# A decoder layer with two attention mixers on eight cores: first weight units in places of their own, small transfers later, own tokens copied by ScalarE, fewer zero matmuls

## Chip, cores and metric

The kernel runs on the 8 cores of one Trainium2 chip. Every core computes 128 of the 1024 tokens and needs no other core. The metric is the device time in microseconds of one launch, that is, of the slowest core; given is the median of several executions.

## What is computed

A post-norm decoder layer in float32 on x (1 x 1024 x 1024), with two causal mixers side by side and a squared-ReLU MLP:

```python
q_a, kc, vc, ks, vs, kw, vw, g_a, q_b, k_b, v_b, gate_a, gate_b = split(u @ w_in)
o_a = nsa_attention(q_a, kc, vc, ks, vs, kw, vw, g_a, ...)   # compressed + selected + window of 512
o_b = banded_attention(q_b, k_b, v_b, slopes, 128, sinks)    # window of 128, with sinks
merged = sigmoid(gate_a) * (o_a @ w_branch_a) + sigmoid(gate_b) * (o_b @ w_branch_b)
h = layer_norm(alpha * x + merged @ w_out)
out = layer_norm(alpha * h + square(relu(h @ w_up)) @ w_down)
```

The compressed branch needs keys kc and values vc of all 1024 tokens, summed in blocks of 32 tokens with a position term (pos) and put through a small MLP. The x of a core is rotated so that its own 128 tokens are the last ones (OWN = 896).

## The kernel before

**Three products for one.** Every float32 operand is split into a high part in fp32r, written by ScalarE (`activation Copy`), and a low part, value minus high, written by VectorE (`tensor_tensor subtract`). TensorE multiplies high x high, high x low and low x high. x becomes `xh` (L767) and `xl` (L1018), a weight unit becomes `w_hi` (L731) and `w_lo` (L967; it overwrites the raw weights in their place). So each slice goes DMA, ScalarE, VectorE, TensorE.

**Units and rings.** All weights come in units of up to 1 MB (`UNITS`): kv0 to kv3 (256 KB: two tiles of 128 rows for kc and vc), kb (512 KB), q0 to q3 (1 MB each), v0, v1, cmp_w1_0 to 3, kw, ks, gates, branch, out, up, down. Raw units live in the places of `RAW_RING`. A unit takes the usable place whose last holder is oldest; before SP loads it, SP waits on `unit_done` until TensorE has finished that holder (L611 on). Five places of 8 KB per partition are usable from the first unit on. kv0 to kv3 and kb take them, and so q0 waits for kv0, q1 for kv1, q2 for kv2, q3 for kv3 and v0 for kb. SP's queue is in order: a waiting load holds all the later ones.

**The first stage.** x arrives in nine parts (`X_PARTS`): slice 0 (128 features x 1024 tokens) in two halves of 512 tokens, slices 1 to 7 whole (512 KB each). SP issues kv0, the two halves, slice 1, kv1, slices 2 and 3, kv2, 4 and 5, kv3, 6 and 7, kb, then the rest (L623 to L632). ScalarE and VectorE go in the same order, then kb, q0 to q3 (L763 to L769; L1014 to L1030). TensorE multiplies each part as it comes (L1306 to L1328, matmuls at L1323): 6 matmuls of 512 columns for a half, 12 for a slice. Ahead of them it runs 11 matmuls on zeros (`stay_warm`, L1300), and 6 more behind each of the two halves:

```python
            if part < 2:
                stay_warm(6)
```

Then come kb, and q0 to q3 and the values (L1275).

**VectorE behind the first stage.** Behind the low part of kb VectorE waits for the sinks and the query number (both from GpSimd's transfers), writes `sink_neg` (L1022) and `seen` (L1024), splits q0 and q1, then forms the blocks of kc from TensorE's banks (`cx_raw`, L1003, four instructions, which need `pos_t`, another small transfer, and all of kv3), then q2, q3, v0, the keys of the small window, v1, the blocks of vc, and so on.

**GpSimd** starts with four small DMAs (`pos_t`, `w2`, `sink_row`, `query`: L655 to L658, 0.22 MB), writes the identity matrix and the zero edges, waits for the last `xl`, and copies the own tokens' `xh` and `xl` to `xoh` and `xol` (L672, L673), which the gates' products use much later.

From the attention part on, the order on each engine comes from a planner (`attention_order`); it is not touched, nor is anything behind v1.

Of the kernel before, what the change touches and what calls it, by code (L numbers as in the profile page):

```python
# [21 lines left out]
F32 = mybir.dt.float32  # L22
# [5 lines left out]
P = 128  # L28
SEQ = 1024
# [30 lines left out]
QUARTERS = [slice(q, q + QUARTER) for q in range(0, D_MODEL, QUARTER)]  # L60


X_PARTS = [(0, slice(0, HALF)), (0, slice(HALF, SEQ))] + [(k, slice(0, SEQ)) for k in range(1, KT)]

KVW = KV * HEAD_DIM
COL_QA = 0
# [33 lines left out]
LAST = len(UNITS) - 1  # L100
QUERIES_AT = 194
WINDOW_KEYS_AT, TURNS_AT = 147, 77
RAW_RING = ([(3 + 8 * i, 0, LAST) for i in range(5)] + [(67, INPUT_READ + 6, LAST), (WINDOW_KEYS_AT, U["out0"], LAST)]
            + [(107, U["out1"], LAST), (115, U["out2"], LAST), (QUERIES_AT, U["out3"], LAST)]
            + [(TURNS_AT + 16 * i, U["up3"], LAST) for i in range(2)] + [(177, U["up3"], LAST)])
HI_RING = ([(43 + 8 * i, 0, LAST, 0) for i in range(3)] + [(169 + 8 * i, 0, U["q3"], 0) for i in range(2)]
           + [(186, LATE + 2, LAST, LATE)] + [(at, U["up0"], LAST, U["out0"]) for at in (123, 139)])

# [175 lines left out]
def layer(nc, x_t, x_own, key_token, query_token, weights, cmp_w2, cmp_pos, sinks, ln, out):  # L284
# [7 lines left out]
    def sem(name):  # L292
        return ctx.enter_context(nc.semaphore(name))
# [22 lines left out]
    def raw_slot(name, at, dt=F32):  # L316

        if at in (TURNS_AT, TURNS_AT + 16):
            return sb(name, at, [P, 4, 2, HALF], dt)[:, :, 0, :]
        return sb(name, at, [P, UNIT], dt)  # L320

    w_raw = [raw_slot(f"w_raw{i}", at) for i, (at, _, _) in enumerate(RAW_RING)]
    w_lo = [raw_slot(f"w_lo{i}", at, F32R) for i, (at, _, _) in enumerate(RAW_RING)]
    w_hi = [sb(f"w_hi{i}", at, [P, UNIT], F32R) for i, (at, _, _, _) in enumerate(HI_RING)]


# [278 lines left out]
    @block.sync  # L605
    def _(sp):
        def load_unit(n):
            if RAW_BEFORE[n] is not None:

                sp.wait_ge(unit_done, RAW_BEFORE[n] + 1)  # L610
            elif RAW_RING[RAW_SLOT[n]][0] == WINDOW_KEYS_AT:  # L611
                sp.wait_ge(scores_done, len(PARTS))
            elif RAW_RING[RAW_SLOT[n]][0] == QUERIES_AT:
                sp.wait_ge(scores_done, len(PARTS))
            elif RAW_RING[RAW_SLOT[n]][0] in (107, 115):
                sp.wait_ge(probs_turned, ATT[5]["block0"])
            elif n >= LATE:
                sp.wait_ge(values_done, BLOCKS)
            elif n > INPUT_READ:

                sp.wait_ge(unit_done, INPUT_READ + 1)
                sp.wait_ge(own_copied, 2)
            source = weights[n].rearrange("p t (h c) -> p (t h) c", c=HALF) if n >= U["up0"] else weights[n]  # L623
            sp.dma_start(unit(w_raw, RAW_SLOT, n), source).then_inc(w_loaded[RAW_SLOT[n]], 16)


        for part, (k, cols) in enumerate(X_PARTS):
            if part == 0 or (k % 2 == 0 and k > 0):
# [23 lines left out]

    @block.gpsimd
    def _(pool):
        pool.dma_start(pos_t[:, :, :], cmp_pos).then_inc(pos_in, 16)  # L655
        pool.dma_start(w2[:, :, :], cmp_w2).then_inc(w2_in, 16)
        pool.dma_start(sink_row[:, :], sinks.partition_broadcast(P)).then_inc(sinks_in, 16)
        pool.dma_start(query[:, :], query_token).then_inc(query_in, 16)  # L658
        pool.memset(ident[:, :], 0.0).then_inc(ident_step, 1)
        pool.wait_ge(ident_step, 1)  # L660
        pool.affine_select(out=ident[:, :], in_=ident[:, :], pattern=[[-1, P]], compare_op=ALU.not_equal,
# [6 lines left out]
            pool.memset(blocks[:, :, :, CB - 1:CB], 0.0).then_inc(edge_ready, 1)  # L668


        pool.wait_ge(xl_ready, len(X_PARTS))
        pool.tensor_copy(xoh[:, :, :], xh[:, :, OWN:SEQ]).then_inc(own_copied, 1)  # L672
        pool.tensor_copy(xol[:, :, :], xl[:, :, OWN:SEQ]).then_inc(own_copied, 1)  # L673


        pool.wait_ge(q_turned, 2)
        pool.dma_start(t_slc[:, :], key_token.partition_broadcast(P)).then_inc(key_in, 16)
# [39 lines left out]
    def _(act):  # L717
# [3 lines left out]
                split_half(n, half)  # L721

        def split_half(n, half):
            act.wait_ge(w_loaded[RAW_SLOT[n]], 16 * (RAW_USE[n] + 1))
            done_before = HI_RING[HI_SLOT[n]][3]
            if HI_BEFORE[n] is not None:
                act.wait_ge(unit_done, HI_BEFORE[n] + 1)
            elif done_before:
                act.wait_ge(unit_done, done_before)
            tiles = halves_of(n)[half]  # L730
            act.activation(hi_of(n)[:, tiles], unit(w_raw, RAW_SLOT, n)[:, tiles], ACT.Copy).then_inc(w_hi_ready, 1)  # L731
# [29 lines left out]


        for part, (k, cols) in enumerate(X_PARTS):  # L763
            if part == 0 or (k % 2 == 0 and k > 0):
                split(U["kv0"] + k // 2)
            act.wait_ge(x_loaded[part], 16)
            act.activation(xh[:, k, cols], x_raw[:, k, cols], ACT.Copy).then_inc(xh_ready, 1)  # L767
        for name in ("kb", "q0", "q1", "q2", "q3"):
            split(U[name])  # L769
        act.wait_ge(unit_done, U["kb"] + 1)  # L770
        keys_high("swa", KB_BANK)
# [186 lines left out]
    def _(dve):  # L958
# [53 lines left out]

        dve.memset(idle[:, :], 0.0).then_inc(idle_ready, 1)
        for part, (k, cols) in enumerate(X_PARTS):  # L1014
            if part == 0 or (k % 2 == 0 and k > 0):
                split(U["kv0"] + k // 2)
            dve.wait_ge(xh_ready, part + 1)
            dve.tensor_tensor(xl[:, k, cols], x_raw[:, k, cols], xh[:, k, cols], ALU.subtract).then_inc(xl_ready, 1)  # L1018
# [251 lines left out]
    def _(pe):  # L1270
# [29 lines left out]
                pe.matmul(ps[:, IDLE_BANK, :], idle[:, 0:P], idle[:, :], start=True, stop=True)  # L1300

        pe.wait_ge(idle_ready, 1)
        stay_warm(11)


        for part, (k, cols) in enumerate(X_PARTS):  # L1306
            n, t = U["kv0"] + k // 2, k % 2
            edges = [slice(c, c + HALF) for c in range(cols.start, cols.stop, HALF)]
            for kind, bank in enumerate((KC_BANK, VC_BANK)):
# [3 lines left out]
                for hi_w, hi_x in ((True, True), (False, True), (True, False)):  # L1313
# [479 lines left out]
```

## Time and profile before

| what | value |
|---|---|
| median of 3 runs | 303.26 us (303.13 to 303.33) |
| the profiled execution's own time | 302.99 us |
| its span, slowest core (7) | 301.2 us |
| spans of all cores | 297.8 to 301.2 us |
| TensorE busy | 286.7 us (95% of the span) |
| VectorE busy | 254.8 us (85%) |
| ScalarE busy | 215.1 us (71%) |
| GpSimd busy | 45.6 us (15%) |
| HBM read | 70.57 MB |

PE is TensorE (PEld its weight loads), DVE VectorE, ACT ScalarE, POOL GpSimd, SP SyncE. The span goes from the first to the last instruction of a core. A time stands for one execution; the profile shows each core of it by itself, and the slowest core makes the time. A busy share near 100% on TensorE says that it had an instruction in flight, not that nothing could be moved ahead of it.

### The profile page before, as it was taken

What the parts mean: (1) busy time and instruction counts of PE and PEld (TensorE: products, weight loads), DVE (VectorE), ACT (ScalarE), POOL (GpSimd) and SP (SyncE); (2) the same over time, 40 slices, a digit from 0 to 9 for tenths busy, and PEclk for the clock granted to TensorE, in tenths of its full rate; (3) what the DMA queues carried; (4) which work ended last, traced back from release to release, by engine and by line L of the source; (5) the groups of instructions that cost most, each with busy time, mean ns of one, the idle gap of its engine ahead of it and who ended that gap; (6) DMA issues with size and microseconds to landing.
All of it is one profiled execution on the core that took longest, in us unless ns stands there. A gap on an engine that the chain in (4) does not pass through costs nothing.

```text
span 301.2 us, 4162 instructions; the slowest of 8 cores (297.8 to 301.2 us)
## 1 busy us (share of the span) xinstructions
PE 286.7 (95%) x1478; PEld 236.5 (79%) x1478; DVE 254.8 (85%) x377; ACT 215.1 (71%) x333; POOL 45.6 (15%) x55
## 2 busy tenths in 40 slices
PE   8879999999999999899999999989999999999990
PEld 3458889999998887688888776757788888888880
DVE  2378999997986789999996999899989889889495
ACT  3376559556679598979799993818968879879520
POOL 4003000054011410893353000000000000000000
PEclk9979999999999999999999999999999999999997
DMA  6998489325783078403746999999999999999001
GB/s 192 263 336 283 153 320 317 134 70 196 223 282 139 0 257 302 143 0 141 261 157 222 293 330 339 343 344 346 345 338 307 322 338 344 348 329 347 2 2 70
DMA packets 14949, 71.37 MB, mean 237 GB/s; under 512 B 1424, under 2 KB 1696, under 8 KB 8528
## 3 DMA queue, kind: packets, MB, share of 16 engines
q1 hardware_dynamic: 14480, 70.23, 68.9%
q0 software_dynamic: 304, 0.74, 1.1%
q8 instruction: 12, 0.20, 0.3%
q10 hardware_dynamic: 144, 0.13, 0.1%
q14 instruction: 9, 0.07, 0.1%
HBM read 70.57 MB, written 0.52 MB: 236 GB/s over the span
## 4 chain that ended last, share of the span: by engine, by line
PE 78%; DVE 13%; DMA 4%; ACT 1%; issue 1%; SPq 1%; POOL 1%; DVEq 0%
PE ps L1275 44%; PE ps L1689 13%; PE ps L1323 6%; DVE w_lo L967 4%; DMA x_raw<-x_t 4%; PE ps L1476 3%; PE ps L1463 3%; PE ps L1448 2%; PE ps L1589 2%; DVE pt_lo L1110 2%; DVE p_wc L1094 2%; PE ps L1670 1%; DVE k_slc L975 1%; PE ps L1439 1%; ACT k_slc L738 1%
## 5 line engine op out<-in xcount | busy, mean ns | idle before, releaser
L967 DVE TENSOR_TENSOR w_lo<-w_raw,w_hi 128x1024 fp32r<-128x1024 f32 (+3 forms) x126 | 138.3, 1143 | 12.4 <-ACT w_hi L731 11.7
L731 ACT ACTIVATE w_hi<-w_raw 128x1024 fp32r<-128x1024 f32 (+3 forms) x126 | 117.2, 984 | 14.1 <-DMA w_raw<-w_q 8.0
L1275 PE MATMUL ps<-w_hi,turned_hi 128*128 128x512 f32 (+1 forms) x68 | 26.5, 390 | 0.0
L1275 PE MATMUL ps<-w_hi,turned_lo 128*128 128x512 f32 (+1 forms) x68 | 25.7, 379 | 0.0
L1275 PE MATMUL ps<-w_lo,turned_hi 128*128 128x512 f32 (+1 forms) x68 | 25.7, 377 | 0.0
L1110 DVE TENSOR_TENSOR pt_lo<-ps,pt_hi 128x512 fp32r<-128x512 f32 (+1 forms) x32 | 21.2, 685 | 2.8 <-ACT pt_hi L831 2.6
L831 ACT ACTIVATE pt_hi<-ps 128x512 fp32r<-128x512 f32 (+1 forms) x32 | 18.1, 595 | 1.9 <-PE ps L1463 1.7
L1275 PE MATMUL ps<-w_hi,xh 128*128 128x256 f32 (+3 forms) x56 | 18.6, 333 | 0.0
L1275 PE MATMUL ps<-w_hi,xl 128*128 128x256 f32 (+3 forms) x56 | 18.5, 331 | 0.0
L1275 PE MATMUL ps<-w_lo,xh 128*128 128x256 f32 (+3 forms) x56 | 18.5, 330 | 0.0
L1689 PE MATMUL ps<-w_hi,u_hi 128*128 128x512 f32 x56 | 17.5, 393 | 0.6 <-DVE u_lo L1245 0.6
L1018 DVE TENSOR_TENSOR xl<-x_raw,xh 128x1024 fp32r<-128x1024 f32 (+1 forms) x9 | 10.0, 1107 | 9.2 <-ACT xh L767 9.1
L1689 PE MATMUL ps<-w_lo,u_hi 128*128 128x512 f32 x56 | 17.3, 390 | 0.0
L1689 PE MATMUL ps<-w_hi,u_lo 128*128 128x512 f32 x56 | 17.2, 389 | 0.0
L708 POOL TENSOR_SCALAR p_wc<-p_wc,row_s,gate 128x640 f32<-128x640 f32 (+1 forms) x16 | 15.8, 1001 | 6.1 <-DVE row_s L1105 6.1
L767 ACT ACTIVATE xh<-x_raw 128x1024 fp32r<-128x1024 f32 (+1 forms) x9 | 8.7, 965 | 9.1 <-DMA x_raw<-x_t 9.0
L1275 PE MATMUL ps<-xh,w_hi 128*128 128x320 f32 (+3 forms) x48 | 14.9, 336 | 0.0
L1275 PE MATMUL ps<-xh,w_lo 128*128 128x320 f32 (+3 forms) x48 | 14.8, 336 | 0.0
L1275 PE MATMUL ps<-xl,w_hi 128*128 128x320 f32 (+3 forms) x48 | 14.8, 336 | 0.0
L1275 PEld LDWEIGHTS ps<-w_hi,turned_lo 128*128 128x128 f32 x68 | 12.8, 188 | 2.5
L1275 PEld LDWEIGHTS ps<-w_lo,turned_hi 128*128 128x128 f32 x68 | 12.8, 189 | 2.2
L1275 PEld LDWEIGHTS ps<-w_hi,turned_hi 128*128 128x128 f32 x68 | 12.8, 188 | 2.2
(207 smaller groups left out, 665.6 us busy)
## 6 DMA issues: line engine op xcount, KB each, us to landing
w_raw<-w_up SPq DMA_DIRECT2D x16, 1024.0 KB, 20.0
w_raw<-w_down SPq DMA_DIRECT2D x16, 1024.0 KB, 21.3
w_raw<-w_gate SPq DMA_DIRECT2D x8, 1024.0 KB, 7.3
w_raw<-w_q SPq DMA_DIRECT2D x4, 1024.0 KB, 6.2
w_raw<-w_cmp_w SPq DMA_DIRECT2D x4, 1024.0 KB, 7.2
w_raw<-w_branch SPq DMA_DIRECT2D x4, 1024.0 KB, 5.4
w_raw<-w_out SPq DMA_DIRECT2D x4, 1024.0 KB, 13.8
x_raw<-x_t SPq DMA_DIRECT2D x7, 512.0 KB, 13.5
```

The costliest lines, as they stand in the source:

```text
L708: pool.tensor_scalar(row, row, row_s[:, c:c + 1], 1.0 if what == "swa" else gate[:, column:column + 1], ALU.mult, ALU.mult).then_inc(probs ...
L731: act.activation(hi_of(n)[:, tiles], unit(w_raw, RAW_SLOT, n)[:, tiles], ACT.Copy).then_inc(w_hi_ready, 1)
L767: act.activation(xh[:, k, cols], x_raw[:, k, cols], ACT.Copy).then_inc(xh_ready, 1)
L831: act.activation(pt_hi[t % PT_RING][0:rows, :, :], ps[0:rows, T_BANKS[t % 2], :].rearrange("p (r q) -> p r q", r=R), ACT.Copy).then_inc(pt ...
L967: dve.tensor_tensor(lo_of(n)[:, tiles], unit(w_raw, RAW_SLOT, n)[:, tiles], hi_of(n)[:, tiles], ALU.subtract).then_inc(w_lo_ready, 1)
L1018: dve.tensor_tensor(xl[:, k, cols], x_raw[:, k, cols], xh[:, k, cols], ALU.subtract).then_inc(xl_ready, 1)
L1110: dve.tensor_tensor(pt_lo[t % PT_RING][0:rows, :, :], ps[0:rows, T_BANKS[t % 2], :].rearrange("p (r q) -> p r q", r=R), pt_hi[t % PT_RING] ...
L1275: done = pe.matmul(to, stat, moving[columns], start=first and n == 0, stop=last and n == 2)
L1323: done = pe.matmul(to, (hi_of if hi_w else lo_of)(n)[:, t, columns], (xh if hi_x else xl)[:, k, c], start=k == 0 and hi_w and hi_x, stop=k ...
L1463: done = pe.transpose(ps[0:rows, T_BANKS[t % 2], r * P:(r + 1) * P], probs(u)[:, r, at:at + rows], ident[:, :])
L1476: done = pe.matmul(ps[:, OUT_BANK, :], value_block(u, i)[0:rows], pt[t % PT_RING][0:rows, :, :].rearrange("p r q -> p (r q)"), start=first ...
L1689: done = pe.matmul(ps[:, SUM_BANK[half], :], stat[:, f, :], down_columns(part, n, t, cols), start=j == 0 and f == 0 and i == 0, stop=half ...
```

## The change

Five edits at the start of the program, none behind v1.

- kv0 to kv3 and kb get places of their own (`FIRST_AT`: 147 to 155, free at that time, sized to what they hold). The five large places are usable from q0 on, so q0 to q3 and v0 are loaded without a wait (`LOADED_FIRST`).
- kv0 is loaded as two tiles of 128 rows, the second between x's second half and slice 1; ScalarE and VectorE split it in that order too.
- GpSimd's four small DMAs move behind its memsets, and behind the fourth `xh` (both halves, slices 1 and 2).
- ScalarE, not GpSimd, copies the own tokens, between kb and q0, once the last `xl` is there.
- TensorE runs 10 zero matmuls at the start instead of 11, and none behind the half tiles.

```diff
+HALVED = 1
-X_PARTS = [(0, slice(0, HALF)), (0, slice(HALF, SEQ))] + [(k, slice(0, SEQ)) for k in range(1, KT)]
+X_PARTS = ([(k, slice(half * HALF, (half + 1) * HALF)) for k in range(HALVED) for half in range(2)]
+           + [(k, slice(0, SEQ)) for k in range(HALVED, KT)])
...
+LOADED_FIRST = U["q0"] + 5
...
-RAW_RING = ([(3 + 8 * i, 0, LAST) for i in range(5)] + [(67, INPUT_READ + 6, LAST), (WINDOW_KEYS_AT, U["out0"], LAST)]
+FIRST_AT = {147 + 2 * i: 2 * P * 2 for i in range(KT // 2)} | {155: KT * P}
+RAW_RING = ([(3 + 8 * i, U["q0"], LAST) for i in range(5)] + [(67, INPUT_READ + 6, LAST), (WINDOW_KEYS_AT, U["out0"], LAST)]
...
+            + [(at, n, n) for n, at in enumerate(FIRST_AT)])
...
@@ SP
+            elif n < LOADED_FIRST:
+                pass
...
-            if part == 0 or (k % 2 == 0 and k > 0):
+            if part == 0:
+                sp.dma_start(raw_of(U["kv0"])[:, 0, :], weights[U["kv0"]][:, 0, :]).then_inc(first_tile_in, 16)
+            elif k == 1 and cols.start == 0:
+                sp.dma_start(raw_of(U["kv0"])[:, 1, :], weights[U["kv0"]][:, 1, :]).then_inc(w_loaded[RAW_SLOT[U["kv0"]]], 16)
+            elif k % 2 == 0 and k > 0 and cols.start == 0:
                 load_unit(U["kv0"] + k // 2)
...
@@ GpSimd
-        pool.dma_start(pos_t[:, :, :], cmp_pos).then_inc(pos_in, 16)
-        pool.dma_start(w2[:, :, :], cmp_w2).then_inc(w2_in, 16)
-        pool.dma_start(sink_row[:, :], sinks.partition_broadcast(P)).then_inc(sinks_in, 16)
-        pool.dma_start(query[:, :], query_token).then_inc(query_in, 16)
...
-        pool.wait_ge(xl_ready, len(X_PARTS))
-        pool.tensor_copy(xoh[:, :, :], xh[:, :, OWN:SEQ]).then_inc(own_copied, 1)
-        pool.tensor_copy(xol[:, :, :], xl[:, :, OWN:SEQ]).then_inc(own_copied, 1)
-
+        pool.wait_ge(xh_ready, HALVED + 3)
+        pool.dma_start(pos_t[:, :, :], cmp_pos).then_inc(pos_in, 16)
+        pool.dma_start(w2[:, :, :], cmp_w2).then_inc(w2_in, 16)
+        pool.dma_start(sink_row[:, :], sinks.partition_broadcast(P)).then_inc(sinks_in, 16)
+        pool.dma_start(query[:, :], query_token).then_inc(query_in, 16)
...
@@ ScalarE
-        for name in ("kb", "q0", "q1", "q2", "q3"):
+        split(U["kb"])
+        act.wait_ge(xl_ready, len(X_PARTS))
+        act.activation(xoh[:, :, :], xh[:, :, OWN:SEQ], ACT.Copy).then_inc(own_copied, 1)
+        act.activation(xol[:, :, :], xl[:, :, OWN:SEQ], ACT.Copy).then_inc(own_copied, 1)
+        for name in ("q0", "q1", "q2", "q3"):
             split(U[name])
...
@@ TensorE
-        stay_warm(11)
+        stay_warm(10)
...
-            if t == 1:
+            if t == 1 and cols.stop == SEQ:
                 done.then_inc(unit_done, 1)
-            if part < 2:
-                stay_warm(6)
```

How the order moves, at the two places that the prediction speaks of. First SyncE from kb's load on; `w_raw_71` and `w_raw_84` are kb's place before and now, and `unit_done` is the wait for TensorE. Before:

```order
10 L624 DMA w_raw_71<-w_kb 128x1024
11 L624 DMA w_raw_67<-w_q 128x2048 [waits unit_done]
12 L624 DMA w_raw_68<-w_q 128x2048 [waits unit_done]
13 L624 DMA w_raw_69<-w_q 128x2048 [waits unit_done]
14 L624 DMA w_raw_70<-w_q 128x2048 [waits unit_done]
15 L624 DMA w_raw_71<-w_v 128x1632 [waits unit_done]
16 L624 DMA w_raw_67<-w_v 128x1632 [waits unit_done]
```

Now:

```order
11 L637 DMA w_raw_84<-w_kb 128x1024
12 L637 DMA w_raw_67<-w_q 128x2048
13 L637 DMA w_raw_68<-w_q 128x2048
14 L637 DMA w_raw_69<-w_q 128x2048
15 L637 DMA w_raw_70<-w_q 128x2048
16 L637 DMA w_raw_71<-w_v 128x1632
17 L637 DMA w_raw_67<-w_v 128x1632 [waits unit_done]
```

The same loads stand in the same order; the first wait is now v1's.

Second ScalarE from x's last slices (L767, now L786) to q1; the two halves of a unit are one row. Before:

```order
10 L767 ACTIVATE xh<-x_raw 128x1024 x2
11 L731 ACTIVATE w_hi_97<-w_raw_71 128x512 x2
12 L731 ACTIVATE w_hi_93<-w_raw_67 128x1024 x2
13 L731 ACTIVATE w_hi_94<-w_raw_68 128x1024 x2
14 L731 ACTIVATE w_hi_95<-w_raw_69 128x1024 x2
```

Now:

```order
11 L786 ACTIVATE xh<-x_raw 128x1024 x2
12 L748 ACTIVATE w_hi_107<-w_raw_84 128x512 x2
13 L789 ACTIVATE xoh<-xh 128x1024
14 L790 ACTIVATE xol<-xl 128x1024
15 L748 ACTIVATE w_hi_103<-w_raw_67 128x1024 x2
16 L748 ACTIVATE w_hi_104<-w_raw_68 128x1024 x2
17 L748 ACTIVATE w_hi_105<-w_raw_69 128x1024 x2
```

The two copies stand ahead of q0, and all that follows in ScalarE's queue is behind them.

## Rows read from the trace of the kernel before

**Rows 1.** Cores of the profiled execution: span and mean granted TensorE clock.

```profile
core 0: 299.6 us, clock 0.995
core 1: 298.4 us, clock 0.995
...
core 3: 300.3 us, clock 0.992
...
core 7: 301.2 us, clock 0.988
```

**Rows 2.** Chain of waits, core 7: start us, us, what.

```profile
3.06 12.44 DMA x_raw<-x_t
...
16.73 18.38 PE ps L1323 x72
```

**Rows 3.** Chain of waits, core 3.

```profile
20.61 11.21 DMA w_raw<-w_q
...
32.94 1.01 DVE w_lo L967
...
35.30 1.11 DVE cx_raw L1003
...
66.02 7.62 PE ps L1275 x48
```

**Rows 4.** Chain of waits, core 1.

```profile
33.46 1.11 DVE cx_raw L1003
```

**Rows 5.** Chain of waits, core 0.

```profile
24.67 1.07 ACT xh L767
...
26.99 2.04 DVE w_lo L967 x2
...
34.56 1.11 DVE cx_raw L1003
```

**Rows 6.** Timeline of GpSimd, core 0: start us, us, instruction, idle before.

```profile
27.06 1.43 POOL L672 CAST xoh<-xh 128x1024 fp32r<-128x1024 f32 x1 [22.53 <-DVE xl L1018]
```

**Rows 7.** DMA queues and issues of core 7, 0 to 12 us: KB each, landing us.

```profile
q0 software_dynamic: 160, 0.22, 13.3%
...
x_raw<-x_t SPq DMA_DIRECT2D x7, 512.0 KB, 13.5
...
query<-query_token POOLq DMA_DIRECT2D x1, 0.5 KB, 8.8
```

**Rows 8.** Windows of core 3, 0 to 15 us: sum; last, clock, DMA share, GB/s.

```profile
0.00:5.00 5.00, 3.82 (x10) 1.35 (x11) 1.11 (x3) 2.01 (x3) 3.22 (x13) 1.00 0.55 123
5.00:10.00 5.00, 4.50 (x18) 2.05 (x17) 1.38 (x2) 1.26 (x2) 0.00 (x0) 1.00 0.95 274
10.00:15.00 5.00, 5.00 (x23) 3.52 (x24) 3.12 (x4) 3.28 (x5) 0.00 (x0) 1.00 0.97 310
```

**Rows 9.** The same window of core 7, 5 to 10 us.

```profile
5.00:10.00 5.00, 4.57 (x19) 2.32 (x18) 1.18 (x2) 1.29 (x2) 0.00 (x0) 1.00 0.82 253
```

**Rows 10.** Windows of core 7, 18 to 22 us (first number after the stretch: TensorE busy).

```profile
18.00:20.00 2.00, 2.00 (x5) 1.61 (x6) 2.00 (x4) 1.54 (x3) 0.00 (x0) 0.50 0.94 319
20.00:22.00 2.00, 2.00 (x7) 1.56 (x7) 1.36 (x2) 1.46 (x3) 0.00 (x0) 0.71 1.04 339
```

**Rows 11.** Timeline of ScalarE, core 3: the last xh, kb, q0, q1.

```profile
23.90 1.06 ACT L767 ACTIVATE xh<-x_raw 128x1024 fp32r<-128x1024 f32 x1 [1.94 <-DMA x_raw<-x_t]
25.15 1.15 ACT L731 ACTIVATE w_hi<-w_raw 128x512 fp32r<-128x512 f32 x2 [0.19 <-DMA w_raw<-w_kb]
28.53 2.01 ACT L731 ACTIVATE w_hi<-w_raw 128x1024 fp32r<-128x1024 f32 x2 [2.23 <-DMA w_raw<-w_q]
31.85 2.01 ACT L731 ACTIVATE w_hi<-w_raw 128x1024 fp32r<-128x1024 f32 x2 [1.31 <-DMA w_raw<-w_q]
```

**Rows 12.** Timeline of core 7: zeros behind the second half tile; ScalarE at q3.

```profile
10.14 1.47 PE L1300 MATMUL ps<-idle 128*128 128x512 bf16 x6
...
41.05 2.01 ACT L731 ACTIVATE w_hi<-w_raw 128x1024 fp32r<-128x1024 f32 x2 [4.47 <-DMA w_raw<-w_q]
```

**Rows 13.** Timeline of TensorE, core 3: the first matmul of q2's unit.

```profile
41.44 0.50 PE L1275 MATMUL ps<-w_hi,xh 128*128 128x512 f32 x1 [1.64 <-DVE w_lo L967]
```

More of the change, by code:

```diff
@@ L102 @@
 WINDOW_KEYS_AT, TURNS_AT = 147, 77
-RAW_RING = ([(3 + 8 * i, 0, LAST) for i in range(5)] + [(67, INPUT_READ + 6, LAST), (WINDOW_KEYS_AT, U["out0"], LAST)]
+FIRST_AT = {147 + 2 * i: 2 * P * 2 for i in range(KT // 2)} | {155: KT * P}
+RAW_RING = ([(3 + 8 * i, U["q0"], LAST) for i in range(5)] + [(67, INPUT_READ + 6, LAST), (WINDOW_KEYS_AT, U["out0"], LAST)]
             + [(107, U["out1"], LAST), (115, U["out2"], LAST), (QUERIES_AT, U["out3"], LAST)]
-            + [(TURNS_AT + 16 * i, U["up3"], LAST) for i in range(2)] + [(177, U["up3"], LAST)])
+            + [(TURNS_AT + 16 * i, U["up3"], LAST) for i in range(2)] + [(177, U["up3"], LAST)]
+            + [(at, n, n) for n, at in enumerate(FIRST_AT)])
 HI_RING = ([(43 + 8 * i, 0, LAST, 0) for i in range(3)] + [(169 + 8 * i, 0, U["q3"], 0) for i in range(2)]
@@ L320, in raw_slot, with raw_place @@
         return sb(name, at, [P, UNIT], dt)
-    w_raw = [raw_slot(f"w_raw{i}", at) for i, (at, _, _) in enumerate(RAW_RING)]
-    w_lo = [raw_slot(f"w_lo{i}", at, F32R) for i, (at, _, _) in enumerate(RAW_RING)]
+    def raw_place(name, i, dt=F32):
+        at, first, last = RAW_RING[i]
+        return sb(name, at, [P, FIRST_AT[at]], dt) if first == last else raw_slot(name, at, dt)
+    w_raw = [raw_place(f"w_raw{i}", i) for i in range(len(RAW_RING))]
+    w_lo = [raw_place(f"w_lo{i}", i, F32R) for i in range(len(RAW_RING))]
     w_hi = [sb(f"w_hi{i}", at, [P, UNIT], F32R) for i, (at, _, _, _) in enumerate(HI_RING)]
@@ L723, in split_half @@
         def split_half(n, half):
-            act.wait_ge(w_loaded[RAW_SLOT[n]], 16 * (RAW_USE[n] + 1))
+            if n == U["kv0"] and half == 0:
+                act.wait_ge(first_tile_in, 16)
+            else:
+                act.wait_ge(w_loaded[RAW_SLOT[n]], 16 * (RAW_USE[n] + 1))
             done_before = HI_RING[HI_SLOT[n]][3]
@@ L763, in _ @@
         for part, (k, cols) in enumerate(X_PARTS):
-            if part == 0 or (k % 2 == 0 and k > 0):
+            if k < 2 and cols.start == 0:
+                split_half(U["kv0"], k)
+            elif k % 2 == 0 and cols.start == 0:
                 split(U["kv0"] + k // 2)
@@ L1014, in _ @@
         for part, (k, cols) in enumerate(X_PARTS):
-            if part == 0 or (k % 2 == 0 and k > 0):
+            if k < 2 and cols.start == 0:
+                split_half(U["kv0"], k)
+            elif k % 2 == 0 and cols.start == 0:
                 split(U["kv0"] + k // 2)
```

1 line of the change is left out of this document (added).

## The prediction

> **What bounds the kernel now.** Read first the spans of the cores: the time is that of the slowest, core 7 with 301.2 us, while cores 0, 3 and 1 end at 299.6, 300.3 and 298.4 [rows 1]. The profiled execution took 302.99 us, 1.8 more than its longest span; the median of the three runs is 303.26, so 2.06 us lie on top of a span of 301.2. A measurement of this kernel tells about 0.2% (0.6 us) from no change.
>
> Then read the chain of waits, of core 7 and of cores that are not the last, over the first 66 us. They differ. On core 7 the third slice of x (asked for at 3.06) lands only after 12.44 us; TensorE resumes at 16.73 and has no pause in the kv stage from there, 18.38 us [rows 2]. On core 3 TensorE isn't the chain. Unit q1 is asked for when unit kv1 is finished (20.61), lands 11.21 us later, goes through ScalarE, and from 32.94 VectorE never rests: both halves of q1, the first cx_raw at 35.30, and so on until TensorE takes the chain back at 66.02 [rows 3]. Core 1 has the same chain with cx_raw at 33.46, 1.84 us earlier, and ends 1.9 us earlier [rows 1, 4]. So **what a core has lost by cx_raw it carries to its end**: the end less the start of cx_raw is 298.4 - 33.46 = 264.9 us on core 1 and 300.3 - 35.30 = 265.0 on core 3. Core 0 is a third case: cx_raw at 34.56, again 265.0 before its end, on a chain through the last slice of x (ScalarE at 24.67) and the low part of kb, 2.04 us for two halves [rows 5]. GpSimd copies the own tokens beside it from 27.06 on [rows 6].
>
> What is read from this: three paths can decide when cx_raw starts. (A) q1's landing: on core 3 cx_raw comes 35.30 - 31.82 = 3.5 us after it [rows 3]. (B) the queues of ScalarE and VectorE behind the last slice of x. (C) TensorE's end of kv3, which on core 7 is 16.73 + 18.38 = 35.1. The change touches all three.
>
> **Small transfers later.** In the first 12 us GpSimd's queue (q0) takes 13.3% of the DMA engines' time, 1.6 us of each, for 0.22 MB [rows 7]. Between 5 and 10 us the engines are busy for 0.95 of the time on core 3 and 0.82 on core 7, and move 274 and 253 GB/s [rows 8, 9], where core 7 reaches 339 at 20 us [rows 10]. Issued behind the fourth converted slice, the small transfers no longer stand between x's first slices. But they still come before q1 has landed, so their 1.6 us return; only idle share is won: 0.05 x 5 and 0.03 x 5 are 0.4 us on core 3, 0.18 x 5 is 0.9 on core 7. I take **0.7 us**, the middle, for everything that lands after. The lower end is 0. The upper end is full speed: core 3 moved (123 + 274 + 310) x 5 = 3535 KB in 15 us [rows 8], where 12.7 us from its first packets (about 2.3) at 339 would have moved 4305, 2.3 us more. For the third slice the gain is larger, up to 1.6 + 0.7, and that is what core 7 needs.
>
> **Small places.** q0 to q3 and v0 no longer wait for TensorE to finish a kv unit. For q1 this is worth nothing beyond the 0.7: on core 3 ScalarE begins q1 3.3 us after q0 (28.53, 31.85 [rows 11]), and 1.05 MB in 3.3 us is 318 GB/s, so q1 came as fast as the engines can bring it. It is worth something for q3, which on core 7 left ScalarE idle for 4.47 us [rows 12].
>
> **ScalarE copies.** Two more activations of 128x1024, like xh's 1.07 us [rows 5], in a row 2.0 as the two halves of q0 [rows 11], between kb and q0. Path B, from the start T of ScalarE's last xh: to the end of kb 2.4 (23.90 to 26.30 [rows 11]), copies 2.0, first half of q0 1.1 (31.85 to 32.94), then four halves on VectorE at 1.18 (two from 32.94 to 35.30): T + 10.3 with the gaps. Before, core 0 needed 34.56 - 24.67 = 9.9. So the copies cost 0.4 us on path B: without GpSimd beside it VectorE gains some 0.8 on kb (two halves of 128x512 are worth one of 1.18), and gives it back waiting for ScalarE. With T at 24.67 - 0.7 core 0 starts cx_raw at 34.3. On core 3, T = 23.90 - 0.7 gives 33.5, so path A still decides there: 35.30 - 0.7 = 34.6.
>
> **No zeros.** They took 1.47 us behind each half tile, in which TensorE would mostly have waited for x [rows 12]. Gone, they are worth nothing to cx_raw: with the third slice 2.3 us sooner and no fall of the clock (1.6 us, below) even core 7's TensorE is done with kv3 at 35.1 - 3.9 = 31.2, some 3 us before 34.6, and the other cores' slices came no later. Loading kv0 in two pieces costs SP one issue more (about 0.4 us, its queue runs ahead of the engines) and lets the first tile start a few tenths sooner: nothing.
>
> **The sum.** The latest cx_raw moves to 34.6 (core 3); core 0 has 34.3, and core 7, without its late slice, much the same. End: 34.6 + 265.0 = 299.6, 1.6 us under 301.2. The profiled execution would take 302.99 - 1.6 = 301.4 and the median **301.7 us**. The rest of the program is unchanged and moves as a block. VectorE has no slack there, and TensorE will run ahead of it and wait before q2, as on core 3 now for 1.64 us [rows 13].
>
> **The clock.** Core 7's TensorE, after its wait up to 16.73, had a granted clock of 0.50 (1.2 GHz) from 18 to 20 us and 0.71 up to 22: 1.0 + 0.6 = 1.6 us lost [rows 10]. After core 3's wait of 1.64 us there was no such stretch. The Trainium skill, TensorE: Matmul & The Clock Gate, section on HAM oscillation, says that a kernel whose short bursts of matmuls alternate with waits for DMA falls back to half clock again and again. By that rule, with which core 7's rows agree, the gaps that the zeros filled are each a risk. It is rival 4 below.
>
> **Rivals.**
> (1) *The early transfers don't speed up* (0 for 0.7): core 3 at 35.3, end 300.3, time 302.4. For it: the bytes are the same. Against: the idle shares. Chance 0.16.
> (2) *They speed up by all of 2.3*: core 3 at 33.0, core 0 at 32.7, end 298.0, time 300.1. Chance 0.12.
> (3) *Core 7's third slice stays late.* Its row tells how long it took, not why; if GpSimd's packets weren't the cause, TensorE again starts at 16.7 and the end stays 301.2: time 303.2, no change. Against: it was asked for while those packets were served. Chance 0.10.
> (4) *The clock falls*, without the zeros or in TensorE's wait before q2. A fall in the kv stage costs TensorE 1.6 us, hidden by its lead of 3 us over cx_raw. One after the wait before q2 costs 1.6, half of it covered by later waits for VectorE: 301.7 + 0.8 = 302.5. Chance 0.08.
> (5) *Slower: the small transfers land late.* VectorE waits for the sinks and the query number right before q0, and all the rest of its queue stands behind. The last of the four leaves at about 15.7 (fourth xh done near 13.8 on a slow core, plus four issues). The query number landed 8.8 us after its issue [rows 7]; then it would be there at 24.5, ahead of the need at T + 3.5 = 26.7. But SP's queue is deeper by then, and x's slices take 13.5 us [rows 7]. With a landing time of L, cx_raw starts at 15.7 + L + 0.3 + 4.7; today's end needs 36.2, so from L = 15.5 on each us costs one: at L = 20, 305.7 and a time of 307.8. Chance 0.06. The Trainium skill, DMA: Bandwidth & Descriptors, section on queues, rings and completion order, lets each DMA engine take turns between its queues packet by packet; by that rule the few packets pass SP's backlog, and the time stays 301.7. The 8.8 beside 13.5 agree.
>
> **How the numbers follow.** Forecast 0.48, rivals as given. Faster by over 0.2% (below 302.65): the forecast, (1), (2) and half of (4), less a tail of the forecast: 0.77. Within: (3) and what is left of these: 0.17. Slower: (5), 0.06. The range leaves out (5) and the outermost part of (2) and reaches up to (3): 300.3 to 303.2.
>
> **What would show it.** Right: the second and third slice of x are converted 1 to 3 us sooner; core 7 has no stretch at 0.50; the chain runs through q1 or ScalarE's copies and VectorE, with the latest cx_raw at 34.0 to 35.0; the end less cx_raw is still 265; q0 to v0 are issued in one row near 10 us. Wrong: cx_raw still after 35 on some core; a wait of VectorE for sinks or query; half clock after 36; or a block behind cx_raw that is not 265 long, because VectorE's queue from cx_raw to 66 was not the bound that I take it for.

## The result and the profile after

| | before | changed |
|---|---|---|
| median | 303.26 us | 306.31 us (304.96 to 306.91, 5 runs) |
| ratio, 95% interval | | 1.0102 (1.0070 to 1.0133) |
| span of the slowest core, profiled execution | 301.2 us | 304.4 us |
| mean span of its 8 cores | 299.2 us | 301.5 us |

The kernel is slower by 1.0%, where 301.7 us had been forecast. The slowest core has lost more (3.2 us) than the mean one (2.3 us). Some executions of these kernels are slower because the cores of one die (half of the chip) run at a lower granted clock; they are left out of every median, ratio and span here.

**Cores.** First the spans and clocks of the changed kernel; [rows 1] answer to them.

```profile
core 0: 303.2 us, clock 0.990
core 1: 299.4 us, clock 0.995
...
core 6: 304.4 us, clock 0.984
core 7: 301.0 us, clock 0.990
```

Cores 1 and 7 are within 1 us of where they were, cores 0 and 6 are 3.6 and 6.6 us later than before (299.6 and 297.8). So something strikes some cores and spares others.

**Chain of waits, core 6** (start us, us, what); [rows 3] are its counterpart.

```profile
10.13 24.39 DMA w_raw<-w_q
34.52 0.02 issue
34.54 1.07 ACT w_hi L748
35.61 0.02 issue
35.64 1.01 DVE w_lo L990
...
38.00 1.11 DVE cx_raw L1026
...
44.14 15.16 PE ps L1300 x72
```

It is path A, as forecast, and cx_raw comes 3.5 us behind q1's landing, as before. But q1 lands at 34.52. On core 3 it had been 31.82 [rows 3], and the forecast made it 0.7 us earlier. It was asked for at 10.13 and waited for nothing; the engines took 24.39 us to bring it.

**Where the engines lost that time.** Windows of cores 6 and 1 in the changed kernel, in each the stretch from 15 and that from 20 us (last three numbers: clock, DMA share, GB/s).

```profile
15.00:20.00 5.00, 5.00 (x24) 4.08 (x23) 4.39 (x7) 3.15 (x5) 0.91 (x2) 1.00 1.06 332
20.00:25.00 5.00, 5.00 (x24) 4.14 (x23) 1.57 (x3) 1.06 (x1) 0.00 (x0) 1.00 0.72 208
...
15.00:20.00 5.00, 5.00 (x23) 4.13 (x22) 3.77 (x6) 3.49 (x6) 0.94 (x2) 1.00 1.02 317
20.00:25.00 5.00, 5.00 (x23) 4.13 (x22) 3.20 (x6) 3.21 (x4) 0.00 (x0) 1.00 1.03 388
```

Core 6 falls from 332 to 208 GB/s, which over 5 us are 620 KB, or 1.9 us at its own rate of before. Core 1 rises to 388 in the same stretch. The queues in the 2 us from 19 to 21 say a part of why; core 6 first, then core 1 (packets, MB, share of 16 engines):

```profile
q0 software_dynamic: 76, 0.14, 76.5%
q1 hardware_dynamic: 73, 0.24, 33.4%
...
q1 hardware_dynamic: 141, 0.51, 69.7%
q0 software_dynamic: 111, 0.15, 26.3%
```

For the same 0.14 to 0.15 MB the packets of GpSimd's queue take 76.5% of the engines' time on core 6 and 26.3% on core 1. (The two shares of core 6 add up to 110%: packets overlap on an engine, so a packet's time is not all its own.) Behind them, on core 6:

```profile
21.00:22.00 1.00, 1.00 (x7) 0.81 (x6) 0.00 (x0) 0.99 (x1) 0.00 (x0) 1.00 0.45 156
22.00:23.00 1.00, 1.00 (x6) 0.84 (x5) 0.98 (x1) 0.00 (x0) 0.00 (x0) 1.00 0.52 180
```

Here GpSimd's queue takes under 1% of the engines' time, and still they are busy only half of it, though q1, asked for at 10.13, has not landed. This loss in the full stream, from 19 to 24 us, is called the hole below. It has two parts, long packets and then idle engines; what makes them idle is open.

The packets of GpSimd's queue are the small transfers: issued from 13.55 on, served at 18 to 24 us, in the full stream ahead of x's last slices, kb, q0 and q1. Their landing times on core 6 (KB, us to landing) and ScalarE's timeline behind them:

```profile
w<-cmp_w POOLq DMA_DIRECT2D x1, 192.0 KB, 6.6
pos_t<-cmp_pos POOLq DMA_DIRECT2D x1, 16.0 KB, 6.2
sink_row<-sinks POOLq DMA_DIRECT2D x1, 4.0 KB, 7.8
query<-query_token POOLq DMA_DIRECT2D x1, 0.5 KB, 10.1
```

```profile
26.63 1.06 ACT L786 ACTIVATE xh<-x_raw 128x1024 fp32r<-128x1024 f32 x1 [4.64 <-DMA x_raw<-x_t]
28.51 1.15 ACT L748 ACTIVATE w_hi<-w_raw 128x512 fp32r<-128x512 f32 x2 [0.82 <-DMA w_raw<-w_kb]
29.57 1.05 ACT L789 ACTIVATE xoh<-xh 128x1024 fp32r<-128x1024 f32 x1
30.52 1.04 ACT L790 ACTIVATE xol<-xl 128x1024 fp32r<-128x1024 f32 x1
31.47 1.99 ACT L748 ACTIVATE w_hi<-w_raw 128x1024 fp32r<-128x1024 f32 x2
34.54 2.01 ACT L748 ACTIVATE w_hi<-w_raw 128x1024 fp32r<-128x1024 f32 x2 [1.09 <-DMA w_raw<-w_q]
```

ScalarE waits 4.64 us for the last slice of x. The two copies take 2.1 us, and behind q0 it still waits 1.09 us for q1: they cost nothing here.

**TensorE before q2.** Timeline of TensorE and two windows, all of core 6 ([rows 13] is the counterpart; in the windows the number ahead of the last two is the clock):

```profile
44.14 0.79 PE L1300 MATMUL ps<-w_hi,xh 128*128 128x512 f32 x1 [4.17 <-DVE w_lo L990]
```

```profile
40.00:45.00 5.00, 0.86 (x2) 0.77 (x3) 4.91 (x5) 4.31 (x8) 0.00 (x0) 0.73 0.90 306
45.00:50.00 5.00, 5.00 (x14) 3.86 (x14) 4.94 (x7) 2.89 (x4) 0.00 (x0) 0.58 0.17 70
```

It waits 4.17 us, and its granted clock is 0.73 on the mean of this stretch and 0.58 in the next 5 us, so most of these are at 1.2 GHz. From cx_raw (38.00) to core 6's end are 304.4 - 38.0 = 266.4 us, 1.4 more than the 265.0 of the cores that kept their clock.

Over the cores, ScalarE's start on the third slice of x moved from 13.3 us on average to 12.4, but its start on the last slice from about 23.0 to 24.3. The first is the gain that the change aimed at (the second slice gained 0.3 us), the second is the hole.

### The profile page after: what moved, and what is told of

It is laid out like the page before. It is cut to its first block, busy times and chain, and to the rows that moved or that the text cites. A ratio compares the mean times of both kernels' runs of the same rounds, so it can differ in the third digit from the quotient of the medians.

```text
span 304.4 us, 4137 instructions; the slowest of 8 cores (299.4 to 304.4 us)
## 1 busy us (share of the span) xinstructions
PE 286.7 (94%) x1465; PEld 235.8 (77%) x1465; DVE 253.1 (83%) x377; ACT 216.7 (71%) x335; POOL 41.3 (14%) x53
## 4 chain that ended last, share of the span: by engine, by line
PE 72%; DVE 13%; DMA 8%; SPq 3%; ACT 1%; issue 1%; POOL 1%; DVEq 0%
PE ps L1300 42%; PE ps L1712 13%; DMA w_raw<-w_q 8%; DVE w_lo L990 5%; PE ps L1499 4%; PE ps L1486 4%; PE ps L1471 2%; PE ps L1612 2%; DVE cx_raw L1026 2%; SPq L647 2%; PE ps L1462 1%; SPq L637 1%; DVE pt_lo L1135 1%; PE ps L1693 1%; DVE k_slc L998 1%
## 5 line engine op out<-in xcount | busy, mean ns | idle before, releaser
L1300 PE MATMUL ps<-w_hi,turned_hi 128*128 128x512 f32 (+1 forms) x68 | 26.5, 389 | 0.0
L1300 PE MATMUL ps<-w_hi,xh 128*128 128x256 f32 (+3 forms) x56 | 20.0, 357 | 4.2 <-DVE w_lo L990 4.2
L1300 PE MATMUL ps<-w_lo,xh 128*128 128x256 f32 (+3 forms) x56 | 19.5, 348 | 0.0
L1300 PE MATMUL ps<-w_hi,xl 128*128 128x256 f32 (+3 forms) x56 | 19.3, 345 | 0.0
L786 ACT ACTIVATE xh<-x_raw 128x1024 fp32r<-128x1024 f32 (+1 forms) x9 | 8.7, 965 | 12.8 <-DMA x_raw<-x_t 12.8
L1300 PEld LDWEIGHTS ps<-w_hi,xh 128*128 128x128 f32 x56 | 11.2, 199 | 5.9 <-DVE w_lo L990 5.1
```

The lines of the kernel that those rows point to most:

```text
L1300: done = pe.matmul(to, stat, moving[columns], start=first and n == 0, stop=last and n == 2)
```

## The experiments

Each kernel is compared with the kernel before, measured beside it on the same chip. The last two columns come from the spans that every run lists for each core: the mean over all 8 cores, and the mean of the slowest core, each less the same figure of before there. Where two kernels ran on different chips, compare ratios and these columns, not times.

| kernel | median us | ratio (95%) | mean core | slowest core |
|---|---|---|---|---|
| e1_small_first | 303.47 | 1.0018 (0.9992, 1.0045) | +0.57 | +0.41 |
| e2_before_small_later | 305.70 | 1.0097 (1.0062, 1.0132) | +1.22 | +2.78 |
| e3_small_late_hardware_queue | 304.89 | 1.0068 (1.0041, 1.0094) | +1.72 | +1.86 |
| e7_loads_wait_again | 305.39 | 1.0101 (1.0041, 1.0161) | +1.51 | +2.87 |
| e9_only_w2_late | 303.17 | 1.0031 (1.0011, 1.0051) | +0.57 | +0.90 |
| e10_only_w2_early | 305.00 | 1.0093 (1.0066, 1.0121) | +1.29 | +2.55 |
| e11_small_first_loads_wait | 302.62 | 1.0014 (0.9993, 1.0035) | +0.22 | +0.29 |
| e12_w2_much_later | 302.93 | 1.0025 (1.0002, 1.0048) | +0.09 | +0.73 |
| e19_sinks_alone_later | 304.19 | 1.0066 (1.0044, 1.0089) | +1.30 | +1.78 |
| e16_three_at_58us | 302.78 | 1.0002 (0.9974, 1.0029) | -0.13 | +0.23 |
| e17_three_at_58us_loads_wait | 302.04 | 0.9997 (0.9979, 1.0015) | -0.19 | -0.35 |
| e18_before_three_at_58us | 301.42 | 0.9973 (0.9958, 0.9988) | -0.79 | -1.07 |
| e20_e18_scalar_copies | 300.38 | 0.9943 (0.9921, 0.9966) | -0.99 | -1.58 |
| e21_e18_no_zeros | 301.07 | 0.9971 (0.9952, 0.9990) | -0.61 | -0.89 |
| e22_e18_places_only | 301.35 | 0.9980 (0.9957, 1.0003) | -0.44 | -0.75 |
| e24_e18_pos_from_sync | 300.53 | 0.9947 (0.9927, 0.9967) | -0.95 | -1.72 |
| e25_best_parts | 312.43 | 0.9964 (0.9942, 0.9986) | -0.39 | -1.32 |
| e26_best_parts_with_places | 313.02 | 0.9977 (0.9950, 1.0004) | -0.43 | -0.67 |

The last two ran on a chip whose cores all had a mean granted clock of about 0.935, where the others have 0.99; the kernel before took 314.13 us there. Their ratios can be read, their times not be set beside the others.

### One part undone, one part alone

e1 is the changed kernel without this edit, e2 the kernel before with only this edit, for all four transfers:

```diff
-        pool.dma_start(pos_t[:, :, :], cmp_pos).then_inc(pos_in, 16)
...
         pool.memset(ident[:, :], 0.0).then_inc(ident_step, 1)
...
+        pool.wait_ge(xh_ready, 4)
+        pool.dma_start(pos_t[:, :, :], cmp_pos).then_inc(pos_in, 16)
...
```

> The changed kernel with one part undone: GpSimd issues its four small transfers first again. Theory (hole): while these transfers are served the DMA engines nearly stop for about 3 us; behind the fourth converted slice that falls into the full stream ahead of q1, at the start it falls into the slow ramp. Then q1 lands at 29 to 32 us on every core, no stretch from 18 to 26 us is under 250 GB/s, cx_raw starts by 35.5 and the time is 301.5 to 303.0. Rival (backlog of q loads), rival (copies on ScalarE) and rival (zeros): the time stays at 305.5 to 307 and q1 still lands after 33.5 on some core.

> The kernel before with one part of the change alone: the four small transfers are issued behind the fourth converted slice. Theory (hole): a stretch of 2 to 3 us at under 250 GB/s between 17 and 25 us, q1 lands 1.5 to 4 us later than in rows 3, time 305 to 307. Rivals (backlog, copies, zeros): the time stays within 1 us of 303.3, since none of these parts is in it.

Both came in near what the theory of the hole had: 303.47 is a little above its range for e1 (301.5 to 303.0), 305.70 inside that for e2 (305 to 307). Without the edit the change is worth 1.0018, with it 1.0102; the edit alone makes 1.0097. So late small transfers cost 0.8 to 1.0%, 2.5 to 2.9 us, more than first ones, in either kernel. Core 0 of e1, from 20 to 25 us:

```profile
20.00:25.00 5.00, 5.00 (x24) 4.14 (x23) 3.91 (x6) 3.36 (x6) 0.00 (x0) 1.00 1.03 339
```

339 GB/s, where core 0 of the changed kernel has 191. The slowest core pays more than twice what the mean one pays in e2 (+2.78 and +1.22): the hole strikes half the cores, and the kernel's time is that of the worst.

### The backlog of loads

e7 makes q0 to v0 wait again in the changed kernel, e11 does so with the small transfers first:

```diff
             elif n < LOADED_FIRST:
-                pass
+                if n >= U["q0"]:
+                    sp.wait_ge(unit_done, n - U["q0"] + 1)
```

> The changed kernel, q0 to v0 wait again until TensorE has finished kv0, kv1 and so on, so that no backlog of loads stands in SP's queue. Rival (backlog: the loads asked for ahead take the engines from x's slices 6 and 7): the slices 6 and 7 come 1 to 3 us sooner, time 302.5 to 304. Theory (hole): the hole stays, time 305.5 to 307.

> Small transfers first, and q0 to v0 wait for TensorE again as before (places of their own stay). In the kernel with the small ones first, q1 landed 7.6 to 8.8 us behind x's last slice, before 6.2 to 8.3. Theory (backlog costs q1 some tenths: q2 and q3 share the engines with it): q1 lands 6.2 to 8.2 us behind the slice, the time is 0.3 to 1.0 us under that kernel's. Rival (waiting for places is worth nothing): the same time within 0.3 us.

e7 stays at 305.39 (1.0101): the backlog doesn't make the hole. e11 has 1.0014 against e1's 1.0018, within the intervals. Its mean core is 0.35 us better than e1's, on another chip; not enough to call the backlog a cost.

### Which transfer, which queue

e3 issues the four from ScalarE at the same place. e9 leaves only w2 late, e10 only w2 first. e19 moves the sinks alone out of the first stage, behind `pool.wait_ge(cx_ready, 8)` (issued at 53.6 to 58.0 us, by the core), and `sink_neg` with them to ahead of `t_cmp`. e3's edit on ScalarE:

```diff
             act.activation(xh[:, k, cols], x_raw[:, k, cols], ACT.Copy).then_inc(xh_ready, 1)
+            if part == HALVED + 2:
+                act.dma_start(pos_t[:, :, :], cmp_pos).then_inc(pos_in, 16)
...
```

> The changed kernel, the four small transfers at the same place in time, but issued by ScalarE to its own hardware queue instead of GpSimd's software queue. If the software queue is what stops the engines: no stretch under 250 GB/s at 17 to 25 us, time 301.5 to 303.0 (ScalarE pays four issues, about 0.3 us, on its path). If the small packets themselves stop them: the hole is still there, time 305.5 to 307.

> The changed kernel with pos_t, the sinks and the query number issued first again and w2 (the largest, 0.2 MB) alone behind the fourth converted slice. If w2's bytes and rows make the hole: a stretch under 250 GB/s between 18 and 24 us, q1 lands after 33.5 us on some core, 305 to 307. If the spread of one row of sinks over 128 partitions makes it: no hole, 302.5 to 304, like the kernel with all four first (303.6).

> The mirror image: w2 first, pos_t, the sinks and the query number behind the fourth converted slice. If w2's bytes and rows make the hole: no hole at 18 to 24 us, 302.5 to 304. If the spread of the sinks makes it: hole, 305 to 307.

> The changed kernel; of the four small transfers only the sinks (32 B spread over 128 partitions) move on, from about 14.5 us to behind the second cx_raw at about 58 us, where SP's queue is idle; sink_neg moves with them. Theory now (it is the sinks' packets that hold the engines: with only them, pos_t and the query number late it was 305.0, with only w2 late 303.2): q0's packets take under 0.2 of the engines' time at 19 to 21 us on every core, no stretch of 2 us under 200 GB/s there, time 302.3 to 303.8. Rival (any small transfer beside the full stream does it): hole as before, 305 to 307.

The largest transfer is the harmless one. With w2's 192 KB late the ratio is 1.0031; with it first and only pos_t, sinks and query (20.5 KB together) late it is 1.0093, nearly all of the loss. Queues of e10 from 19 to 21 us, core 5 first, then core 0:

```profile
q0 software_dynamic: 28, 0.01, 82.7%
q1 hardware_dynamic: 53, 0.18, 27.9%
...
q1 hardware_dynamic: 167, 0.61, 92.3%
q0 software_dynamic: 88, 0.02, 7.7%
```

On core 5, 28 packets take 0.827 x 2 us x 16 engines = 26.5 us, 0.95 us each on average, and little else gets through beside them: SP's queue moves 0.18 MB where it moves 0.61 on core 0. There 88 packets take 2.5 us, 28 ns each.

Taking the sinks away (e19) removes the long packets. From 19 to 21 us core 4 of the changed kernel, and behind it core 4 of e19, have:

```profile
q0 software_dynamic: 93, 0.21, 98.1%
```

```profile
q1 hardware_dynamic: 117, 0.43, 56.1%
q0 software_dynamic: 76, 0.20, 38.9%
```

No core of e19 is above 38.9% there, where the changed kernel has 98.1% on core 4, 89.8% on core 0 and 76.5% on core 6. So the long packets come with the sinks, one row of 32 B spread over 128 partitions. But the expectation for the time missed: 304.19 and 1.0066, not 302.3 to 303.8. Core 4 still has 262 GB/s from 20 to 25 us, and e3, whose packets on a hardware queue are all short, keeps 1.0068 too. So the loss of about 1% seems to have two parts: some 0.35% goes with the sinks' long packets (the intervals of e19 and of the changed kernel overlap, so this size is not shown), and e3 and e19 keep 0.5% over e1. What they keep is the idle part of the hole: from 21 to 22 us the engines' share is 0.41 on core 4 of e19 and 0.62 on core 1 of e3. In e9, with w2 alone late, no core has it (shares of 0.97 to 1.16 in that stretch). So it comes with pos_t or the query number, or with these beside w2; no run separates the two. e3's own theories, all or nothing, both missed. e19 also pays for a second effect: on its cores 1 and 4, end less cx_raw is about 267, 2 us above the block, behind TensorE's waits of 3.6 us (core 1) and 3.2 us (core 4) before q2.

### Small transfers out of the first stage

e12 has all small transfers first but w2, which stands behind the key numbers' transfer, at 60 to 64.5 us. e16 leaves pos_t first and moves the other three behind the second group of cx_raw in the changed kernel (the labels and the expectations call this place 58 us; in the traces of e16 to e18 the three are issued from 53.3 to 56.6), e17 adds the waits of e11 to it, and e18 is the kernel before with nothing but this edit:

```diff
+        pool.wait_ge(cx_ready, 8)
+        pool.dma_start(w2[:, :, :], cmp_w2).then_inc(w2_in, 16)
+        pool.dma_start(sink_row[:, :], sinks.partition_broadcast(P)).then_inc(sinks_in, 16)
+        pool.dma_start(query[:, :], query_token).then_inc(query_in, 16)
         pool.wait_ge(q_turned, 2)
```

`sink_neg` and `seen` stand right ahead of `t_cmp` in VectorE's queue then. SP's queue has little under way there (on cores 0, 3 and 5 of e18 at most 3.5% of the engines' time from 53.5 to 57 us), and GpSimd has had nothing to do for over 25 us.

> Small transfers first, but w2 much later, behind the key numbers' transfer at about 64 us; compress needs it from about 90 us. Theory: w2 costs 0.3 to 1.0 us of the stream in the first 12 us as well, so q1 lands that much sooner than with all four first, time 0.3 to 1.0 us less than there (302.6 to 303.3). Rival (the slow ramp has other causes and hides it): the same time.

> The changed kernel with pos_t first and w2, the sinks and the query number behind the second cx_raw (about 58 us); sink_neg and seen right ahead of t_cmp. Theory (the sinks and w2 cost the first 12 us 0.5 to 1.5 us of each engine): x's slices and q1 land 0.5 to 1.5 us sooner than with all four first, q1 by 31.3 on every core, cx_raw by 34.8, time 301.0 to 302.5. Rival (the slow ramp hides them at the start): 303 to 304, as with all four first.

> The kernel of e16_three_at_58us with the loads of q0 to v0 waiting again as before. Theory (the backlog costs some tenths): 0.2 to 1.0 us less than that kernel, 300.5 to 302.2. Rival (it costs nothing): within 0.3 of it.

> The kernel before with this one edit alone: pos_t first, w2, the sinks and the query number at about 58 us, sink_neg and seen ahead of t_cmp. Theory (GpSimd's packets take 1.6 us of each engine in the first 12 us, most of it the sinks and w2): 0.5 to 1.5 us less than before, 301.3 to 302.5. Rival: the same within 0.3 us.

e18 is faster than before, 301.42 us and 0.9973, as its theory had it: at the start the three transfers do cost, about 0.8 us on the mean core. e12's theory got its mean core (0.5 us better than e1's), not its time. e16 is only level with before, where 301.0 to 302.5 us was expected. e17's median is 0.7 us under e16's and its slowest core 0.6 us, as its theory had it, but its mean core only 0.06 us, and the intervals overlap: whether the backlog costs something stays open. On the same chip e16's mean core is 0.66 us behind e18's: the rest of the change costs something, where the forecast had nothing.

### The rest of the change, part by part

Each of the next three adds one part to e18; e24 instead lets SyncE ask for pos_t behind kb's load (the diff, also in e25 and e26). e25 is e18 with ScalarE's copies and e24's edit, e26 is e25 with the small places, the loads ahead and kv0 in two pieces.

```diff
             load_unit(n)
+            if n == U["kb"]:
+                sp.dma_start(pos_t[:, :, :], cmp_pos).then_inc(pos_in, 16)
```

> The kernel of e18_before_three_at_58us (ratio 0.9973 to before) with one more part of the change: ScalarE copies the own tokens. Theory as forecast: path B pays 0.4 us, but path A (q1's landing) decides, so nothing: ratio 0.996 to 0.9985. Rival (the copies are the 0.8 us that the changed kernel has lost: on ScalarE they hold q0's high part, and through VectorE everything behind it): 0.999 to 1.001, with cx_raw more than 3.4 us behind q1's landing on the slowest core.

> The kernel of e18_before_three_at_58us without the zero matmuls behind the half tiles. Theory as forecast: nothing, ratio 0.996 to 0.9985. Rival (TensorE falls to half clock early in some executions and is late with kv3): 0.999 to 1.001, with a stretch at clock 0.5 to 0.7 before 30 us on the slowest core and a chain through TensorE.

> The kernel of e18_before_three_at_58us with the small places, the loads of q0 to v0 ahead and kv0 in two pieces, but zeros and GpSimd's copies as before. Theory: these cost the 0.8 us: q1 lands 8.0 to 8.7 us behind x's last slice where it was 7.75 on average over the cores, since q2 and q3 share the engines with it: ratio 0.999 to 1.001. Rival (they are worth nothing, as forecast): 0.996 to 0.9985.

> The kernel of e18_before_three_at_58us with pos_t (16 KB) asked for by SyncE behind kb's load instead of by GpSimd first, so that GpSimd's queue is empty in the first stage. Theory (pos_t's packets took GpSimd's queue 0.2 to 0.9% of the engines' time in the first 40 us, at most 0.4 us): 0.1 to 0.4 us less, ratio 0.996 to 0.9975. Rival: its 128 small packets on SP's queue delay q1 by as much: 0.997 to 0.9985.

> The kernel before with what helped: w2, the sinks and the query number at about 58 us, pos_t from SyncE behind kb, ScalarE copies the own tokens. Theory (the gains of 0.3% each add up, since both bring cx_raw forward on path A or B): ratio 0.991 to 0.994, about 299.5 to 300.3. Rival (both took the same wait away, and q1's landing now bounds): 0.994 to 0.9955, no better than either alone.

> The kernel of e25_best_parts with the small places, the loads of q0 to v0 ahead and kv0 in two pieces. Theory (they cost something beside the copies too): 0.2 to 0.6% above that kernel, the mean span over the cores up by 0.3 to 1.5 us. Rival (the parts only add up and the places alone cost nothing that can be told): within 0.15% of it.

The copies on ScalarE cost nothing and may help: 0.9943, and 0.2 us less on the mean core than e18, on another chip. No zeros: 0.9971, nothing in the median. But in e21's profiled execution the sign that its rival named is there: on core 6, the slowest with 300.3 us, the second half tile is late (ScalarE starts on it at 8.61), the granted clock is 0.93 from 5 to 10 us and 0.73 from 10 to 15, and the chain runs through TensorE's kv stage until 20.79, then through q1's load. The places, the loads ahead and kv0 in pieces: 0.9980, inside the range of e22's rival (worth nothing) and not in its theory's, yet 0.35 us worse on the mean core than e18, 0.4% behind e20 on the same chip. Added up (+0.35 + 0.18 - 0.20) the parts explain 0.33 us of the 0.66 between e16 and e18. But in e26 the places are within 0.15% of e25, as the rival had it. So **that the small places cost something is likely, not shown**, and no run separates the loads ahead from the pieces of kv0. Nor do e20, e24 and e25 show that their gains add up: e20 and e24 came out better than expected, e25 (0.9964) missed both of its ranges (0.991 to 0.994, 0.994 to 0.9955). All three are faster than before, and their intervals lie over each other. The fastest in ratio is e20, 300.38 us: before with the three transfers moved as in e18 and the copies on ScalarE.

## Why the prediction was wrong, point by point

- **The small transfers: wrong, and this decided the sign.** The step was "But they still come before q1 has landed, so their 1.6 us return; only idle share is won", with 0.7 us (0 to 2.3) as the term of the sum. It took the transfers to cost their bytes and their engine time wherever they stand. Measured, three of the four cost about 0.8 us of the mean core at the start (e18), and all four 2.5 to 2.9 us more when served at 18 to 24 us (e1, e2). The slow ramp of the first 10 us is there without them too (core 6 of the changed kernel: 244 GB/s from 5 to 10 us), so there they may stand beside time that is lost anyway; this reading is argued, not tested. In the full stream core 6 fell from 332 to 208 GB/s, ahead of q1, the load that bounds. The lower end of the gain was put at 0, and nothing in the rows excluded a loss.
- **The rival on the other side had the right transfers and the wrong mechanism.** Rival (5) priced them through VectorE's wait for sinks and query. That wait never came: on every core sink_neg and seen ran without a pause, on core 6 at 30.39 for 0.16 us. The kernel came out slower, as this rival alone had it, but by another path. The query number landed 10.1 us after its issue, where 8.8 was forecast. The Trainium skill, DMA: Bandwidth & Descriptors, section on queues, rings and completion order, has each engine take turns by packet; the landing times agree with it (6.2 to 10.1 us on core 6, where kb took 19.8). By the same rule a packet of 0.95 us would hold what is behind it on its engine, which the prediction did not draw from it.
- **The block of 265 us: right, where TensorE kept its clock behind cx_raw.** The end less cx_raw is 265.0 or 265.1 on cores 1, 3, 4 and 5. On cores 2, 0 and 7, whose clock fell behind the wait before q2, it is 265.4, 265.6 and 265.7, on core 6 266.4. It was not 265 on every core before either: on core 7 cx_raw starts at 35.22, 266.0 before the end, because there TensorE and not VectorE is the chain from 35.10 on.
- **Rival (4), the clock after the wait before q2: happened, under-priced.** It was priced at 0.8 us for a wait of 1.64. With q1 3 us late the wait was 4.17, and 1.4 us was lost. Its other half, a fall in the kv stage without the zeros, happened too: cores 3 and 5 have a granted clock of 0.73 and 0.78 from 10 to 15 us and 0.93 and 0.88 up to 20. It was hidden there, as forecast (the block is 265.0 on both). Over all profiled kernels but the last two, the clock fell before 20 us on 29 of the 96 cores without the zeros behind the half tiles and on 1 of the 48 with them (core 7 of before). So the zeros go with a kept clock; that this buys time is not shown (0.9971 without them, 0.9973 with them).
- **Path A and its length: right, its start not** (q1 landed at 34.52 where 31.1 was forecast, cx_raw 3.5 us later at 38.00). Copies 0.4 us on path B: hidden behind q1's landing, as forecast. VectorE's low part of kb takes 1.29 us in place of 2.04 [rows 5] without GpSimd beside it.
- **Core 7's late slice** (rival 3): gone, and the small transfers have a part in it. ScalarE starts on it at 12.36 instead of 15.52. With them first again (e1) it starts at 14.06, no later than on its neighbours there, and the mean over the cores goes back from 12.4 to 13.5; so they explain about 1 us, and the rest of core 7's delay may have been chance. The gain of 1 to 3 us showed on cores 7, 0 (14.46 to 12.03) and 5 (1.0 us); the others moved by between 0.6 us sooner and 0.3 us later.
- **Small places worth nothing for q1:** not better than that, and perhaps 0.3 us worse.

## What to carry to other kernels

A transfer's price depends on where in the stream it stands, and the small ones cost most in the saturated stretch: look for a stretch in which the queues are nearly empty (here 53 to 57 us, behind the last load that bounds) and put them there, as far as their use allows. Bytes do not tell which to move first: beside the full stream 20.5 KB in three transfers (pos_t, sinks, query) cost 0.75% over e1, w2's 192 KB only 0.13%. And with a time that is the slowest core's, a disturbance that strikes half the cores costs the whole of its worst case: read the windows of all cores before and after, not only the slowest.

## What was not expected of the hardware

**One of two neighbours.** In these profiles the stall strikes one core of each pair (0, 1), (2, 3), (4, 5), (6, 7). Windows of the changed kernel, 20 to 25 us, cores 0 and then 7 (cores 1 and 6 stand above):

```profile
20.00:25.00 5.00, 5.00 (x24) 4.14 (x23) 1.87 (x4) 1.06 (x1) 0.00 (x0) 1.00 0.64 191
...
20.00:25.00 5.00, 5.00 (x23) 4.13 (x22) 3.86 (x5) 3.21 (x6) 0.00 (x0) 1.00 1.04 390
```

The four pairs have 191 and 388, 341 and 257, 236 and 369, 208 and 390 GB/s: one slow, one fast, the sums 579 to 605. In e2, e7 and e10 it is again one of each pair by the share of GpSimd's queue, other ones each time (1, 2, 5, 7; 0, 2, 5, 7; 1, 3, 5, 7). It needs no long packets: in e3 and e19 too one core of each pair is 39 to 117 GB/s below the other from 20 to 25 us, where in the kernel before the two differ by at most 22. The Trainium skill, DMA: Bandwidth & Descriptors, section Bandwidth, says that two cores share the bandwidth of one HBM domain. The fast neighbour agrees with it: 390 GB/s on core 7, where it had 321 in this stretch before. Why the sinks' packets take 0.95 us on one of the two is not settled. Whether it is the repeated reading of one short row was not tried.

**A late load has a second price, but not always.** Waits of TensorE of 3 us and more before q2 were mostly followed by a lower clock: on core 6 of the changed kernel 4.17 us and 1.4 us more to the end, on core 0 4.15 us and 0.6 us more, on core 1 of e19 3.59 us and about 2 us more. Core 7 had the fall behind 2.29 us already. On core 4 of the changed kernel it waited 3.70 us, and the end less cx_raw is 265.1, nothing more. What decides is open.
